# Pooling weights folded into the output weights, and a new order of the feed-forward stretch

## The edit

The pooling matrices, transposed and scaled by pool_scale, are multiplied into the first 512 rows of w_out once, in the first main middle; the copy kept in DRAM is the folded one. The pw step is gone from the ring, and the pooled inputs go to MIX directly. In a main stretch all four u come first, into a buffer of their own each; the sums over windows follow in the second half, in an order in which other steps lie between. Attention units are placed by running sums of ScalarE's and TensorE's estimated time, in place of LEAD and HOLD. Gate, value and tanh buffers grow by one each; a down-projection has six pieces in place of four. The squares of the cross-attention residual and the norm are placed after the first u.

```diff
-LEAD = 6
-HOLD = 2
+SLACK = (0.0,) * 8
+HELD = 0.0
+END = 0
...
-MIXER = {0: [("u", 0), ("u", 1)], 3: [("pw", 0)], 6: [("pw", 1)], 7: [("u", 2)], 14: [("pw", 2)], 15: [("u", 3)],
-         24: [("pw", 3)]}
...
+    out = [("u", g) for g in range(4)] if i + 1 < NT else []
     if i < 0:
-        return [(kind, g) for g in range(4) for kind in ("u", "pw")]
...
-PIECES = {"u": (0, 4, 8), "gate": (0, 4, 8), "val": (0, 4, 8), "pw": (0, 1), "sqs": (0, 1), "down": (0, 6, 12, 17, 22)}
+PIECES = {"u": (0, 4, 8), "gate": (0, 4, 8), "val": (0, 4, 8), "sqs": (0, 1), "down": (0, 4, 8, 11, 15, 19, 22)}
+
+MATMUL, TURNED = 0.216, 0.030
+EXPS = (0.49, 0.38, 0.28, 0.17)
+
+def load_of(unit, a):
+
+    kind, _, kt = unit
+    if kind == "pair":
+        return 2 * MATMUL + 8 * TURNED, 0.92
+    j = kt - 4 * a
+    return MATMUL * (4 - j) / 4 + 0.06 + (4 - j) * TURNED, EXPS[j]
+
+def load_of_piece(kind, k0, k1):
+
+    whole = k1 == PIECES[kind][-1]
+    return (k1 - k0) * MATMUL, {"gate": 1.25, "val": 0.75, "sqs": 1.1}.get(kind, 0.0) * whole
+
+SUMS = [("sum", (0, 0)), ("halo", 0), ("sum", (1, 0)), ("pooled", 0), ("sum", (1, 1)), ("halo", 1), ("sum", (2, 0)),
+        ("pooled", 1), ("sum", (2, 1)), ("sum", (2, 2)), ("halo", 2), ("sum", (3, 0)), ("pooled", 2), ("sum", (3, 1)),
+        ("sum", (3, 2)), ("sum", (3, 3)), ("halo", 3), ("pause", 0), ("pooled", 3)]
...
+    start = next((n for n, p in enumerate(pieces) if p[0] == ("u", 3)), 0) if i >= 0 else 0
...
-    room = [1 + (m - 2 in begins) * HOLD for m in range(lead, len(units))]
-    at = [max(0, first_up - (2, 2, 1, 0, 0, 0)[m]) if m < lead else
-          first_up + sum(room[:m - lead + 1]) * (last - first_up) // (sum(room) + 1) for m in range(len(units))]
+    loads = [load_of_piece(p[0][0], p[1], p[2]) for p in pieces[start:last]] + [load_of(u, a) for u in units]
+    share = sum(x for _, x in loads) / max(sum(x for x, _ in loads), 1)
...
-        while m < len(units) and at[m] <= n:
+        while start <= n and m < len(units) and len(later) < 4 and (n >= last or scalar <= share * tensor + SLACK[a]):
             unit(m)
...
+            if (kind, g) == ("u", 0) and i >= 0:
+                order += [("ss", 6), ("ss", 7)]
             order.append(("empty", e))
-            if kind == "u":
-                sums = [("sum", (g, s)) for s in range(g + 3)] + [("pooled", g)]
+            if (kind, g) == ("u", 1) and i >= 0:
+                order += [("norm", c) for c in range(KC)]
+            if i >= 0 and (kind == "down" or kind in ("gate", "val") and g >= 10):
+                one_of(sums)
...
-    GA = [f32(5632 + 512 * j, 512) for j in range(2)]
-    VL = [f32(6656 + 512 * j, 512) for j in range(2)]
-    TH = f32(7680, 512)
+    GA = [f32(5632 + 512 * j, 512) for j in range(3)]
+    VL = [f32(7168 + 512 * j, 512) for j in range(3)]
+    TH = [f32(8704, 512), f32(10544, 512)]
...
+        def fold_pool_weights(j):
+
+            wt = weights("out", 0, j)
+            if j == 0:
+                pe.wait_ge(v_pwt, 4)
+                pe.wait_ge(v_empty, ENTRY0[0])
+            else:
+                pe.wait_ge(a_fo, j)
+            for g in range(4):
+                mm = pe.matmul(DD[3][:, g * 256:(g + 1) * 256], PW[:, g, :], wt[:, g, :], start=(g % 2 == 0),
+                               stop=(g % 2 == 1))
+            mm.then_inc(pe_fo, 1)
...
-                    elif kind == "pw":
-                        pe.wait_ge(v_pl, 4 * a + g + 1)
-                        pe.matmul(PSB[bank], PW[:, g, :], PL, start=True, stop=True).then_inc(pe_pw, 1)
...
+        def folded_pool_weights(j):
+            act.wait_ge(pe_fo, j + 1)
+            act.activation(w_slot(first["out", 0, j])[:, 0:1024], DD[3][:], AF.Copy).then_inc(a_fo, 1)
...
-                last = dve.scalar_tensor_tensor(PL, src[:, 16:528], 1.0 / w, UB[:, 16:528], op0=ALU.mult, op1=ALU.subtract)
+                last = dve.scalar_tensor_tensor(MIX[:, g, :], src[:, 16:528], 1.0 / w, u[:, 16:528], op0=ALU.mult,
+                                                op1=ALU.subtract)
```

More of the change, by code:

```diff
@@ L45 @@
 UNIT0 = [sum(UNITS[:a]) for a in range(NT + 1)]
-MIXER = {0: [("u", 0), ("u", 1)], 3: [("pw", 0)], 6: [("pw", 1)], 7: [("u", 2)], 14: [("pw", 2)], 15: [("u", 3)],
-         24: [("pw", 3)]}
 def ring_entries(i):
+    out = [("u", g) for g in range(4)] if i + 1 < NT else []
     if i < 0:
-        return [(kind, g) for g in range(4) for kind in ("u", "pw")]
[L55 to L59, removed]
+        return out
+    for g in range(NC):
+        out += [("gate", g), ("val", g)]
     out += [("down", oc) for oc in range(8)]
@@ L75, in together @@
     squares = list(range(KC)) if a + 1 < NT else []
+    sums = list(SUMS) if a < NT else []
     pieces = []
@@ L79, in together, with values @@
         pieces += [(entry, cuts[n], cuts[n + 1]) for n in range(len(cuts) - 1)]
-    first_up = next((n for n, p in enumerate(pieces) if p[0][0] == "gate"), 0)
+    start = next((n for n, p in enumerate(pieces) if p[0] == ("u", 3)), 0) if i >= 0 else 0
     last = next((n for n, p in enumerate(pieces) if p[0] == ("down", 5)), len(pieces))
-    entries = []
-    lead = LEAD if i >= 0 else 2
     begins = [m for m, (_, h, kt) in enumerate(units) if kt == 0 and h]
-    room = [1 + (m - 2 in begins) * HOLD for m in range(lead, len(units))]
-    at = [max(0, first_up - (2, 2, 1, 0, 0, 0)[m]) if m < lead else
-          first_up + sum(room[:m - lead + 1]) * (last - first_up) // (sum(room) + 1) for m in range(len(units))]
-    order, later, sums, m, done = [], [], [], 0, -1
-    every = 4 if i < 0 else 0
-    norms = []
+    loads = [load_of_piece(p[0][0], p[1], p[2]) for p in pieces[start:last]] + [load_of(u, a) for u in units]
+    share = sum(x for _, x in loads) / max(sum(x for x, _ in loads), 1)
+    entries, order, later, norms, ends = [], [], [], [], []
+    m = 0
+    tensor = scalar = 0.0
+    def values(m):
+        order.append(("values", m))
+        kind, h, kt = units[m]
+        if kind == "single" and kt == 4 * a + 3:
+            if END:
+                ends.append(("end", h))
+            else:
+                order.append(("end", h))
+            later.extend([("rec", h), ("mult", h)])
+            if h % 2:
+                later.extend([("pause", 0), ("turn", h // 2)])
     def unit(m):
         if m >= 3 and m - 3 in begins:
+            order.extend(ends)
+            ends.clear()
             values(m - 3)
@@ L98, in unit, with one_of @@
             values(m - 2)
[L100 to L111, removed]
+    def one_of(steps):
+        if steps and steps[0][0] != "turn":
+            what = steps.pop(0)
             if what[0] != "pause":
@@ L121, in together @@
     for n, ((kind, g), k0, k1) in enumerate(pieces):
-        while m < len(units) and at[m] <= n:
+        while start <= n and m < len(units) and len(later) < 4 and (n >= last or scalar <= share * tensor + SLACK[a]):
             unit(m)
-            one_later()
+            one_of(later)
+            x, y = load_of(units[m], a)
+            tensor, scalar = tensor + x, scalar + y
+            if m - 2 in begins:
+                scalar += HELD
             m += 1
-        if m == len(units) and done < 0:
-            if units:
+            if m == len(units):
                 values(m - 2)
                 values(m - 1)
-            done = n
+        if n >= start:
+            x, y = load_of_piece(kind, k0, k1)
+            tensor, scalar = tensor + x, scalar + y
         if k0 == 0:
@@ L135, in together @@
         e = len(entries) - 1
-        if kind in ("u", "pw"):
-            order.extend(sums)
-            sums = []
         order.append(("mm", (e, k0, k1)))
-        one_later()
-        if sums:
-            order.append(sums.pop(0))
+        order.extend(ends)
+        ends.clear()
+        one_of(later)
         if norms:
@@ L146, in together @@
                 order.append(("ht1", c))
-        if every and squares and n % every == every - 1:
-            order.append(("square", squares.pop(0)))
+        if i < 0:
+            if squares and n % 4 == 3:
+                order.append(("square", squares.pop(0)))
+            if n >= 2:
+                one_of(sums)
         if k1 == PIECES[kind][-1]:
+            if (kind, g) == ("u", 0) and i >= 0:
+                order += [("ss", 6), ("ss", 7)]
             order.append(("empty", e))
-            if kind == "u":
-                sums = [("sum", (g, s)) for s in range(g + 3)] + [("pooled", g)]
+            if (kind, g) == ("u", 1) and i >= 0:
+                order += [("norm", c) for c in range(KC)]
+            if i >= 0 and (kind == "down" or kind in ("gate", "val") and g >= 10):
+                one_of(sums)
             if kind == "gate" and g:
@@ L164, in together @@
         unit(m)
-        one_later()
+        one_of(later)
+        if later and later[0][0] == "turn":
+            turn()
         m += 1
-    if done < 0 and units:
-        values(m - 2)
-        values(m - 1)
+        if m == len(units):
```

(114 more changed lines are left out.)

33 lines of the change are left out of this document (17 added, 16 removed).

## The program it belongs to

```python
def _pool_mixer(u, pool_w, pool_scale):
    ...
        outs.append((c - c_prev) / cnt[None, :, None] - uf[..., sl])
    pooled = jnp.stack(outs, axis=2).astype(u.dtype)
    mixed = jnp.einsum('bsgc,gcd->bsgd', pooled, pool_w)
    return mixed.reshape(B, S, POOL_WIDTH) * pool_scale
...
        x = x + jnp.concatenate([pool, attn], axis=-1) @ w_out[l]
        x = x + _cross_attention(h, m, w_xq[l], w_xkv[l], xq_norm_g[l], xk_norm_g[l], w_xo[l])
        x = x + _conv_ffn(h, w_up[l], conv_w[l], conv_b[l], w_down[l])
```

## Baseline

| what | before |
|---|---|
| median of 3 runs | 2537.38 us |
| the profiled execution's own time | 2530.57 us |
| its span (slowest core, 6) | 2529.5 us |
| spans of all cores | 2513.5 to 2529.5 us |
| TensorE busy | 2163.0 us (86%) |
| VectorE busy | 1372.1 us (54%) |
| ScalarE busy | 1400.0 us (55%) |
| GpSimd busy | 891.9 us (35%) |
| chain that ended last | TensorE 53%, VectorE 12%, GpSimd 10%, issue 10%, DMA 8%, ScalarE 6% |

### Its profile

The page is one execution under the profiler, slowest core; times in us unless marked ns, Lnnn a source line. Parts: engine busy times, 40 slices in busy tenths (PEclk is TensorE's granted clock), DMA queues, the critical chain, the costliest instruction groups (busy, mean ns, idle before and its releaser), DMA issues.

```text
span 2529.5 us, 46083 instructions; the slowest of 8 cores (2513.5 to 2529.5 us)
## 1 busy us (share of the span) xinstructions
PE 2163.0 (86%) x13758; PEld 1066.1 (42%) x14015; DVE 1372.1 (54%) x2373; ACT 1400.0 (55%) x2434; POOL 891.9 (35%) x1257
## 2 busy tenths in 40 slices
PE   4658887688899879998799988998889989988888
PEld 1423333243444434444344444444445444544333
DVE  3445675166664567356663556635555355542384
ACT  3316453065544666366573667736777368873452
POOL 2343464223532255223542245322453223321043
PEclk9779988899899999999899999999999999999999
DMA  7847888833366333742337433454334542335234
GB/s 151 173 122 170 176 196 202 209 132 103 108 171 183 106 115 109 213 143 94 107 103 222 125 104 105 141 181 140 93 110 127 183 121 81 101 87 181 67 134 134
DMA packets 118653, 349.23 MB, mean 138 GB/s; under 512 B 15728, under 2 KB 21616, under 8 KB 117872
## 3 DMA queue, kind: packets, MB, share of 16 engines
q0 software_dynamic: 70496, 254.87, 36.3%
q1 hardware_dynamic: 47920, 91.39, 12.6%
HBM read 329.99 MB, written 48.76 MB: 150 GB/s over the span
## 4 chain that ended last, share of the span: by engine, by line
PE 53%; DVE 12%; POOL 10%; issue 10%; DMA 8%; ACT 6%; DVEq 0%; ACTq 0%; POOLq 0%; SPq 0%; another core or an unknown queue 0%
PE dd L622 20%; PE dd L981 10%; DMA kept_d<-WR 6%; PE dd L915 6%; PE dd L747 4%; PE dd L935 3%; POOL SCR L605 3%; PE dd L799 3%; DVE SCR L1473 3%; POOL SCR L554 3%; DVE SCR L1476 2%; DVE HT L1296 2%; ACT PT L1209 2%; PE dd L702 1%; DMA SCR<-memT 1%
## 5 line engine op out<-in xcount | busy, mean ns | idle before, releaser
L622 PE MATMUL dd<-HT,WR 128*128 128x512 bf16 (+1 forms) x3501 | 899.9, 392 | 53.0 <-DVE SCR L1476 34.2
L490 POOL DMA_DIRECT2D WR<-kept_d x448 | 250.4, 559 | 962.8 <-PE dd L622 343.9
L622 PEld LDWEIGHTS dd<-HT,WR 128*128 128x128 bf16 x3648 | 332.6, 100 | 405.7 <-issue 116.9
L1209 ACT ACTIVATE PT<-dd 128x1024 bf16<-128x1024 f32 (+4 forms) x472 | 382.8, 827 | 164.2 <-PE dd L915 62.6
L1473 DVE SCALAR_TENSOR_TENSOR SCR<-dd,VEC,SCR 128x511 f32<-128x511 f32 x352 | 262.5, 746 | 240.0 <-ACT ZZ L1224 238.7
L1223 ACT ACTIVATE SCR<-dd,VEC 128x512 f32<-128x512 f32 x352 | 273.2, 776 | 155.8 <-PE dd L622 126.1
L981 PE MATMUL dd<-SCR,WR 128*128 128x512 bf16 x1364 | 321.7, 382 | 21.3 <-DMA WR<-w_dn 16.2
L915 PE MATMUL dd<-QTA,KR 80*128 80x512 bf16 x896 | 273.7, 389 | 35.1 <-ACT PT L1209 30.0
L1476 DVE SCALAR_TENSOR_TENSOR SCR<-dd,VEC,SCR 128x510 f32<-128x510 f32 x352 | 263.5, 748 | 38.5 <-DVE SCR L1473 2.3
L1050 ACT ACTIVATE SCR<-XT 128x512 bf16<-128x512 f32 x128 | 80.6, 629 | 319.3 <-DVE XT L1303 309.2
L605 POOL TENSOR_TENSOR SCR<-SCR 128x512 f32<-128x512 f32 x176 | 224.6, 1276 | 26.7 <-POOL SCR L602 2.2
(11 more groups left out here) (139 smaller groups left out, 2801.3 us busy)
## 6 DMA issues: line engine op xcount, KB each, us to landing
WR<-kept_d POOLq DMA_DIRECT2D x252, 512.0 KB, 4.1
WR<-kept_d POOLq DMA_DIRECT2D x112, 352.0 KB, 4.2
XS<-xT SPq DMA_DIRECT2D x112, 256.0 KB, 5.5
WR<-kept_d POOLq DMA_DIRECT2D x84, 256.0 KB, 3.5
kept_d<-WR POOLq DMA_DIRECT2D x36, 512.0 KB, 8.1
XT<-xT SPq DMA_DIRECT2D x64, 256.0 KB, 6.1
yT<-OST SPq DMA_DIRECT2D x64, 256.0 KB, 6.1
WR<-w_up POOLq DMA_DIRECT2D x22, 512.0 KB, 8.5
```

The costliest lines, as they stand in the source:

```text
L490: pool.dma_start(out=w_slot(n), in_=loads[n][0]).then_inc(ld_w[n % SLOTS], 16)
L622: mm = pe.matmul(PSB[bank][:, 0:cols], wt[:, k, cc * 128:(cc + 1) * 128], src[:, k, 0:cols], start=(k == 0), stop=(k == KC - 1))
L1209: act.activation(PT3[m % 3][:, q0:end], DD[m % 2][:, q0:end], AF.Exp, scale=0.125).then_inc(a_pt, 1)
```

## Forecast, written ahead of the run

TensorE was taken to set the pace, the chain leaving it mostly through other engines' ordered queues. Gains and costs summed as 13 + 16 + 40 + 15 - 8 - 9 = 67 us, giving 2470 us, range 2400 to 2530.

## Measured

The edit saved 1.4% of the run time.

The changed kernel takes 2499.4 us (median of 4 runs, 2493.5 to 2501.4) against 2538.3 us before: the medians are 38.9 us apart, and the ratio is put at 0.9855, 95% interval 0.9841 to 0.9868. The profiled execution after has a span of 2499.0 us on its slowest core; TensorE is busy 2169.2 us of it, VectorE 1363.9, ScalarE 1416.2, GpSimd 885.6. Busy times hardly moved; what moved is waiting, and the granted TensorE clock (0.946 to 0.956 of full speed on the slowest core, over the span).

What follows compares the result with a forecast made beforehand.

Steps and rivals of the forecast that it cites:

- The transposes: TensorE's waits for VectorE's division of finished heads, 70.7 us in 20 waits: 40 us taken as gone.
- Placement: Units placed by ScalarE's remaining share, some moving to the down-projection: 15 of 92.7 us of convolution and exponential waits gone.
- The pooling matmuls: 32 pooling matmuls removed, 0.41 us each: 13 us of work and their 16 us of TensorE waits gone.
- 9 had been set down: Allowance against the gain: some 9 us more of the freed time turns into other waits.
- The fold of the pooling weights into the output weights: Folding the weights once, with its stores held back, costs about 8 us.
- The head changes: Held pieces gone at head starts: 1.7 us exposed at each of 56, 95 us, 2565 us; slower by over 0.5%: 0.11.
- a way that the forecast named: Chain from GpSimd's last pooling add through VectorE's division to TensorE; VectorE waits in its queue for sums just put in.

## Review

### Why the prediction was right in direction and too large

**The main cause.** The kernel became faster mainly because GpSimd's window sums (the adds that build the pooling windows) now stand far enough ahead of VectorE's use of them: one add after each whole gate or value group of eight matmuls, late in the stretch, and the use three such groups behind the last add. VectorE's wait for them fell from 75.6 to 6.2 us, and to nothing outside the first stretch. Before, an add stood after each half of such a group (four matmuls, 0.86 us, against 1.06 us for an add), with the use one half behind the last; the first of the four pooling groups had its adds in a row and the use right behind. With the rest of the change in place, but the adds of every pooling group in a row with the use right behind, the kernel took 2529.0 us with the new placement of the attention units and 2534.9 and 2542.2 us with the old one; with the sums spread it took 2499.4 and 2491.8 us; the kernel before took 2537 to 2538 us. So distance against none is worth 30 to 46 us. That the order before, with its four matmuls of distance, cost as much as a row is not shown by a run of its own; VectorE waited longer for the sums in it, 75.6 us against 50.2 and 55.8.

Stretch i below is the one with the feed-forward of tile i and the attention of tile i + 1; the first stretch, ahead of them, has attention and pooling alone. The timeline of the kernel before shows such a place in stretch 3 (attention of tile 4; start us, us, engine, line; in brackets the idle time before it and who ended it):

```profile
1199.30 3.46 POOL L554 TENSOR_TENSOR SCR<-SCR 128x527 f32<-128x527 f32 x3
...
1202.93 0.69 DVE L1495 SCALAR_TENSOR_TENSOR SCR<-SCR 128x512 bf16<-128x512 f32 x1 [4.73 <-POOL SCR L554]
...
1205.94 1.25 DVE L1532 TENSOR_TENSOR OT<-OS,OR 128x256 bf16<-128x256 f32 x1 [0.17 <-DVE OR L1526]
...
1197.93 0.16 ACT L1224 ACTIVATE ZZ<-dd 128x2 f32<-128x2 f32 x1
...
1205.65 0.63 ACT L1193 ACTIVATE SCR<-SCR 128x512 f32<-128x512 f32 x1 [5.37 <-POOL SCR L602]
...
1207.34 0.58 PE L968 MATMUL dd<-CB,OT 128*128 128x128 bf16 x4 [8.05 <-DVE OT L1532]
```

Three adds, which stand half of a gate or value group apart in the list, run back to back and hold GpSimd for 3.46 us, since it comes to them late, behind a square of the next tile; VectorE, whose next step is the difference that needs the last of them, stands still for 4.73 us with two convolution taps and the division of a finished head behind it; ScalarE's tanh waits 5.37 us for a small add of GpSimd, which itself needs the delayed taps; and TensorE, which needs the division, waits 8.05 us. The Trainium skill, "TensorE: Matmul & The Clock Gate", section "Architectural detail: the array is 16× 32×32, not 1× 128×128", says that ACT (ScalarE) and DVE (VectorE) are "strict FIFO". The trace agrees for VectorE: its next tap had its input from ScalarE at 1198.09 (L1224), and its 4.73 us until 1202.93 passed all the same.

In the changed kernel with the sums in a row the same thing shows at another line, in the same stretch:

```profile
1267.68 1.08 POOL L598 TENSOR_TENSOR SCR<-UB 128x527 f32<-128x527 f32 x1
...
1270.67 2.46 POOL L598 TENSOR_TENSOR SCR<-SCR 128x521 f32<-128x521 f32 x2 [0.43 <-POOL SCR L598]
...
1273.24 0.69 DVE L1577 SCALAR_TENSOR_TENSOR MIX<-SCR,UB 128x512 bf16<-128x512 f32 x1 [2.41 <-POOL SCR L598]
...
1274.29 0.63 ACT L1273 ACTIVATE SCR<-SCR 128x512 f32<-128x512 f32 x1 [4.77 <-POOL SCR L653]
1274.83 0.47 ACT L1289 ACTIVATE PT<-dd 128x384 bf16<-128x384 f32 x1
...
1275.45 0.26 PE L995 MATMUL dd<-QTA,KR 80*128 80x128 bf16 x1 [3.04 <-ACT PT L1289]
```

Here TensorE's wait carries the name of an exponential. GpSimd's small add stood behind its own row of sums, ScalarE's tanh waited 4.77 us for it, the exponential stood behind the tanh, and TensorE waited 3.04 us. In this stretch VectorE waited only 3.1 us for sums in all, yet it is 6.7 us longer than with the sums spread (203.2 against 196.5): the delay also passes through GpSimd's own list.

With the sums spread, in the same stretch, the last add of a pooling group ends at 1253.45, and VectorE uses it at 1258.76 without a wait:

```profile
1250.76 1.06 POOL L595 TENSOR_TENSOR SCR<-SCR 128x525 f32<-128x525 f32 x1
...
1252.38 1.07 POOL L595 TENSOR_TENSOR SCR<-SCR 128x521 f32<-128x521 f32 x1
...
1258.76 0.89 DVE L1574 SCALAR_TENSOR_TENSOR MIX<-SCR,UB 128x512 bf16<-128x512 f32 x1
```

**The transposes.** Forecast: 40 of TensorE's 70.7 us of waits for transposes of finished heads go, as the sums no longer stand before VectorE's division, and the kernel gains as much. The wait lost 51 us, but the kernel did not gain by it, and the near size was luck. With the sums spread and the old placement the transposes still waited 52.9 us, and the kernel took 2491.8 us; with the new placement alone, on the kernel before, they waited 8.7 us, and it took 2571.7 us. The placement empties this row, by ending heads elsewhere, and raises the wait for the second convolution tap from 34.2 to 119.5 us, by more than the row lost. The step that failed was to read the price of a cause off the one line where TensorE met it. The nearer reading is VectorE's wait for the sums: 75.6 us in 25 before, 6.2 us in 2 after. It is a sign of the cause and no price either. The rest of the transposes' waits was put down to heads close to a stretch's end; but one wait of 13.5 us lay in the first stretch, and the other 19 were spread over stretches 0 to 6.

**Placement.** Forecast: 15 of the 92.7 us of waits for the second tap and for exponentials go, as units move where ScalarE has no conversions. This step has the wrong sign. The same three waits came to 103.2 us after (76.3 + 15.8 + 11.1): the exponentials lost 31.6 us, the convolution gained 42.1 us. Placement by ScalarE's share moves units into the down-projection; counted from the kernels' lists, 42 of the 48 units of stretch 0 stand in its first five output blocks (7 before), and 69 of 144 in stretch 6 (23 before). The up-projection that is left bare is paced by VectorE: two taps for the gate, two for the value and the gated product take 2 x (0.744 + 0.749) + 0.932 = 3.9 us a channel group, while its 16 matmuls pass in 3.6 us where nothing holds them. So the rule serves the stretches with long attention, 5 us each in the last two, and costs 9.4 and 6.4 us in stretches 1 and 2. With the old placement and all else kept, the same three waits came to 56.4 us, and the kernel took 2491.8 us, no slower than 2499.4 us.

**The pooling matmuls.** Forecast: 13 us of work and 16 us of waits go. In the total this does not show. All 16.4 us of those waits lay in the first stretch, which GpSimd bounds: it ends with the squares of the next tile, and that wait rose from 6.8 to 23.3 us while the stretch went from 69.6 to 70.6 us. So 16.5 us came back as another wait there alone, where 9 had been set down. The 0.41 us taken for one matmul is the length of its record; 16 of that shape pass in 3.62 us where nothing holds them, so 32 cost nearer 7 us than 13, an estimate. With the matmuls removed, but the sums in a row and the old placement, stretches 1 to 6 were together 15 us shorter than before; the middle with the fold was 5.9 us longer, the first stretch 3.0, other stages took the rest, and the whole kernel was no faster (2534.9 and 2542.2 us). What part of the 15 us is the matmuls' is open: no run puts them back alone.

**The fold of the pooling weights into the output weights.** Forecast: about 8 us. The middle that holds it went from 97.6 to 103.0 us, 5.4 us. **The head changes**, the feared way to a slower kernel (1.7 us at each of 56), stayed small: TensorE's waits for the copies of finished heads are 4.3 and 1.7 us in all.

So 67 us were forecast and 39 us came: 29 us were set down for pooling matmuls whose removal does not show in the total, and 15 us for a placement that gains nothing in the total; against them the spread sums gave some 30 us against sums in a row, by a way that the forecast named but priced at the wrong line. Why single steps cost 14 us more in the first half of the up-projection (2513.6 us) than in the second is open: VectorE's waits for the sums are 6.2 us in both, all of it in the first stretch.

### What to carry to other kernels

Where several engines work through one list in order, put a producer's steps singly between other work, and its consumer far enough behind to cover the producer and what stands ahead of it in its own list, even on engines that are idle half the time. A distance of four matmuls (0.86 us) behind adds of 1.06 us was too little; one of 24, some 5 us, was enough. Against sums in a row that was worth 30 to 46 us of 2538. Price a wait by the engine that is late (what is *it* waiting for?), not by the line on which the busiest engine meets it, since a change of order can move the name and leave the time. A placement that balances one engine should first be checked against the others in every phase: here it balanced ScalarE and left VectorE as the pace of the up-projection.

### What the runs showed of the hardware

A short wait of TensorE can be followed by a spell at the lower clock and so cost a second time. In the changed kernel with the sums in a row, TensorE waited 3.04 us until 1275.45 us; the windows around it (start:end, length, busy us of TensorE, its weight loads, VectorE, ScalarE and GpSimd, granted clock, DMA share, GB/s) read:

```profile
1260.00:1275.00 15.00, 12.04 (x89) 6.01 (x87) 11.32 (x14) 8.46 (x17) 12.83 (x15) 1.00 0.34 111
1275.10:1281.90 6.80, 5.99 (x20) 2.47 (x21) 4.61 (x7) 3.75 (x9) 4.88 (x6) 0.50 0.35 116
1282.00:1290.00 8.00, 8.00 (x53) 3.92 (x52) 6.53 (x11) 6.36 (x11) 2.63 (x4) 1.00 0.47 131
```

The granted clock is 1.00 (2.4 GHz) before the wait, 0.50 (1.2 GHz) for 6.8 us after it, and 1.00 again. The timeline has the up-projection's matmuls on both levels:

```profile
1263.54 3.62 PE L675 MATMUL dd<-HT,WR 128*128 128x512 bf16 x16
...
1277.38 5.41 PE L675 MATMUL dd<-HT,WR 128*128 128x512 bf16 x14
```

That is 0.226 us a matmul against 0.386 us, a mean that takes in the last three of the fourteen, which began after the clock had risen. "TensorE: Matmul & The Clock Gate" of the Trainium skill, Part 1, section "What's actually happening", puts it as "the default state is throttled, and activity releases the throttle". These rows agree, with 0.50 after the idle 3.04 us and 1.00 again once TensorE had worked on. Not every wait has this effect: after one of 2.50 us in the same stretch four matmuls of this form took 1.02 us, against 1.87 us at the lower level. Over that whole stretch, first with the sums in a row, then as changed:

```profile
1171.90:1374.90 203.00, 186.23 (x1365) 93.67 (x1364) 121.05 (x175) 128.61 (x214) 87.52 (x115) 0.96 0.46 135
```

```profile
1160.60:1357.10 196.50, 182.18 (x1366) 92.12 (x1365) 118.27 (x175) 128.28 (x214) 85.89 (x115) 0.98 0.46 139
```

Of the 6.5 us between them 4.1 us is TensorE's busy time, for the same matmuls, and the rest is waiting. Over the span, what the clock withheld from the slowest core, span times (1 - clock), is 2529.5 x 0.054 = 137 us before and 2499.0 x 0.044 = 110 us after: a difference of 27 us. It bounds from above what the clock can have given of the 39 us, since part of that time TensorE was idle anyway. Under the old placement the same product is 2533.8 x 0.053 = 134 us with the sums in a row and 2486.6 x 0.042 = 104 us with them spread, so up to 30 of those 46 us may have come by way of the clock. A higher clock alone does not make a faster kernel: the kernel before with the new placement alone was granted 0.957 and took 2571.7 us.
